# Projecting the first chunk of group 0's values among the third chunk's key steps

**Trace summary.** One profiled execution on the slowest core, in us unless ns is written; L12 is line 12 of the kernel. 1 busy time (PEld: TensorE's weight loads), 2 busy tenths in 40 slices (PEclk: granted clock), 3 DMA queues, 4 the chain that ended last, 5 costly groups with the idle time before them and its releaser, 6 DMA issues.

```text
span 628.2 us, 9729 instructions; the slowest of 8 cores (624.4 to 628.2 us)
## 1 busy us (share of the span) xinstructions
PE 586.0 (93%) x3482; PEld 475.2 (76%) x3482; DVE 397.2 (63%) x964; ACT 241.7 (38%) x574; POOL 193.0 (31%) x205
## 2 busy tenths in 40 slices
PE   0579799999999999999999999999999999999994
PEld 0256566888878887888788878887888788878773
DVE  3887855478748865786578757615651565145867
ACT  0666754260235114511343155314540454045800
POOL 0157373071016301540136012600270028013830
PEclk9969989999999999999999999999999999999998
DMA  7999202020202111120203020201020202015701
GB/s 219 325 300 298 83 2 67 1 84 2 83 2 74 44 54 49 47 72 18 85 17 101 18 69 0 68 1 69 0 68 1 68 2 68 0 34 181 256 1 67
DMA packets 22864, 47.11 MB, mean 75 GB/s; under 512 B 2336, under 2 KB 6688, under 8 KB 22816
## 3 DMA queue, kind: packets, MB, share of 16 engines
q1 hardware_dynamic: 22816, 46.48, 23.3%
HBM read 45.42 MB, written 1.05 MB: 74 GB/s over the span
## 4 chain that ended last, share of the span: by engine, by line
PE 84%; SPq 4%; POOL 4%; DVE 3%; DMA 2%; ACT 2%; issue 1%; DVEq 0%; POOLq 0%
PE proj L1472 20%; PE proj L1474 19%; PE proj L1473 19%; PE st L1566 6%; PE po L1614 3%; SPq L554 2%; PE misc L1598 2%; DMA w_ada_sb<-in_w_ada 2%; PE po L1620 2%; PE st L1405 2%; POOL acc_den L680 1%; POOL late_hi_r L685 1%; PE proj L1501 1%; PE po L1591 1%; PE proj L1503 1%
## 5 line engine op out<-in xcount | busy, mean ns | idle before, releaser
L1472 PE MATMUL proj<-h_hi,w_hi 128*128 128x512 f32 (+1 forms) x608 | 241.6, 397 | 0.0
L1474 PE MATMUL proj<-h_hi,w_lo 128*128 128x512 f32 (+1 forms) x608 | 224.6, 369 | 0.0
L1473 PE MATMUL proj<-h_lo,w_hi 128*128 128x512 f32 (+1 forms) x608 | 224.5, 369 | 0.0
L1472 PEld LDWEIGHTS proj<-h_hi,w_hi 128*128 128x128 f32 x608 | 114.6, 188 | 21.7 <-issue 5.5
L1474 PEld LDWEIGHTS proj<-h_hi,w_lo 128*128 128x128 f32 x608 | 114.5, 188 | 20.1
L1473 PEld LDWEIGHTS proj<-h_lo,w_hi 128*128 128x128 f32 x608 | 114.9, 189 | 14.9 <-issue 0.7
L643 POOL TENSOR_TENSOR w_lo<-w_raw,w_hi 128x512 fp32r<-128x512 f32 x32 | 40.4, 1285 | 254.5 <-ACT w_hi L719 229.7
L680 POOL TENSOR_TENSOR acc_den<-scores,acc_den 128x448 f32<-128x448 f32 (+6 forms) x104 | 83.5, 802 | 14.9
L741 ACT ACTIVATE k_t<-proj 128x512 f32<-128x512 f32 x32 | 19.1, 596 | 145.2 <-PE proj L1474 141.5
L1152 DVE TENSOR_TENSOR st<-st,table 128x32 f32<-128x32 f32 (+1 forms) x128 | 26.5, 207 | 53.2 <-PE st L1566 52.9
L987 DVE TENSOR_TENSOR w_lo<-w_raw,w_hi 128x512 fp32r<-128x512 f32 x32 | 26.7, 875 | 47.9 <-ACT w_hi L719 47.9
(11 more groups left out here) (212 smaller groups left out, 781.9 us busy)
## 6 DMA issues: line engine op xcount, KB each, us to landing
w_raw<-in_w_blocks SPq DMA_DIRECT2D x32, 512.0 KB, 4.0
w_ada_sb<-in_w_ada SPq DMA_DIRECT2D x32, 256.0 KB, 12.0
early_hi<-in_x SPq DMA_DIRECT2D x8, 512.0 KB, 11.8
y_t<-in_w_gate SPq DMA_DIRECT2D x16, 256.0 KB, 3.2
late_lo<-in_x SPq DMA_DIRECT2D x4, 512.0 KB, 9.5
late_hi<-in_w_out SPq DMA_DIRECT2D x4, 512.0 KB, 6.5
late_lo<-in_w_out SPq DMA_DIRECT2D x4, 512.0 KB, 7.9
y_t<-in_x SPq DMA_DIRECT2D x2, 512.0 KB, 11.8
```

Of the source, the lines that this page charges most:

```text
L1472: pe.matmul(out_ap, w_hi[:, hi_slot(b), k, :], hi, start=(k == 0), stop=False)
L1473: pe.matmul(out_ap, w_hi[:, hi_slot(b), k, :], lo, start=False, stop=False)
L1474: ins = pe.matmul(out_ap, w_lo[:, b % 3, k, :], hi, start=False, stop=(k == KT - 1))
```

**Timings so far.**

| what | before |
|---|---|
| time, median of 3 | 628.94 us (628.31 to 629.34) |
| the profiled execution: time, span of its slowest core | 630.1 us, 628.2 us |
| spans of the 8 cores | 624.4 to 628.2 us |
| granted TensorE clock by core | 0.981 to 0.988 |
| TensorE busy | 586.0 us (93%) |
| VectorE, ScalarE, GpSimd busy | 397.2, 241.7, 193.0 us |
| a half of a weight block: high part on ScalarE, low part on GpSimd | 627 ns, 1285 ns (means) |
| group 1's first scores on the chain that ended last | 168.06 us |

**Reference program.**

```python
ada = silu(c) @ w_ada + b_ada
shift, scale, gate = split(ada, 3)
h = layernorm(x) * (1 + scale) + shift
proj = h @ w_in                      # 1024 x 4104
aq, ak, av, ag, bq, bk, bv, bg, bf = split(proj)
ya = diff_attention(aq, ak, av, rel_bias, lam) * silu(ag)         # 4 heads, chunk-causal
log_f = log_sigmoid(bf + b_forget)
yb = forgetting_attention(bq, bk, bv, log_f) * silu(bg)           # 8 heads, causal
y = concat(ya, yb) @ w_out
x = layernorm_affine(2 ** 0.25 * x + gate * y, ln_g, ln_b)
```

**Patch.** Group 0's first chunk of values becomes the third projection job. Its 8 k-steps run two by two ahead of the first four key steps of the third chunk. Its high weights get a place of their own (`first_v`, in the memory of `y_t`), made by ScalarE after the third chunk's deviation is started; their low part is made by GpSimd behind `norm_ready` 3, not by VectorE. The block is loaded earlier, the query block later. The fourth chunk's first forget logits go behind key step 6. In group 0 the value chunks 1 to 3 are left; VectorE makes the low part of the next keys before subtracting the maxima, and the gate, running sums and decay columns before mixing the maps; all 16 value products go between the steps of one key chunk.

```diff
-    for ch in range(NC):
-        jobs.append(("K", 0, ch))
-    jobs.append(("Q", 0, 0))
+    jobs += [("K", 0, 0), ("K", 0, 1), ("V", 0, 0), ("K", 0, 2), ("K", 0, 3), ("Q", 0, 0)]
...
-    uses = [("ZT", 0, pair) for pair in range(NC // 2)]
+    uses = [("ZT", 0, 0), ("VT", 0, 0), ("ZT", 0, 1)]
...
-        return 0 if kind == "V" else 1
+        return 2 if kind == "V" else 1
...
+            first_v = shared.enter_context(nc.sbuf_tensor("first_v", [P, GROUPS // 4, KT, P], F32R))
...
+        def hi_of(b):
+
+            return w_hi[:, hi_slot(b)] if hi_slot(b) < 2 else first_v[:, 0]
...
+        def split_rank(b):
+
+            return (0, 2, 1)[b] if b < 3 else b
+
         def w_lo_on_dve(b):
 
-            return b > 0 and (b % 2 == 0 or b == 1)
+            return b > 0 and b != 2 and (b % 2 == 0 or b == 1)
...
             load_x(2)
+            load_block(2)
             sp.dma_start(sel_sb[:, :, :], selectors.rearrange("b (a n) -> b a n", a=NEAR // SEL)).then_inc(sel_in, 16)
...
-            load_block(1)
-
             sp.wait_ge(ada_rows, 1)
             sp.wait_ge(ada_acc, PIECES * KT)
             load_x(3)
+            load_block(1)
...
             for t in range(NC * KT):
+                if t == PAIRED:
+                    pool.wait_ge(norm_ready, 3)
+                    split_lo(2)
                 if not lo_on_dve(t):
                     split_h(t)
...
             inverse_deviation(2)
+            take_k(0, 0)
+            split_hi(2)
             normalize(2, range(TPC))
-            take_k(0, 0)
+            take_k(0, 1)
...
-                    take_k(0, ch - 1)
                     if ch == 2:
                         take_z(0)
+                    else:
+                        take_k(0, 2)
...
+                if ch == 2 and k == KT - 3:
+                    take_v(0, 0)
...
-            split_hi(2)
             take_q(0)
...
-                take_v(g, 0)
+                    take_v(g, 0)
+                else:
+                    take_v(0, 1)
+                    split_hi(block_of("K", 1))
...
+                if ch == 3 and k == 3:
+                    take_v(0, 0)
             split_w_lo(1)
             lambdas()
             bias_tables()
-            split_w_lo(2)
             take_z(1)
...
-                take_v(g, 0)
+                take_v(g, 0 if g else 1)
                 take_max(g)
+                if g == 0:
+                    split_w_lo(block_of("K", 1))
...
-                split_w_lo(block_of("K", g + 1))
+                if g:
+                    split_w_lo(block_of("K", g + 1))
                 take_v(g, 3)
                 if g == 0:
                     log_forget()
+                    silu_gate(0)
+                    take_running_sums()
+                    decay_columns()
...
-                if g == 0:
-                    take_running_sums()
                 if kinds[g] == "A":
                     mix_maps(g)
-                silu_gate(g)
+                if g:
+                    silu_gate(g)
...
-                if g == 0:
-                    decay_columns()
                 finish_group(g)
...
+                if ch == 2 and k < KT // 2:
+                    project("V", 0, 0, steps=range(2 * k, 2 * k + 2))
+                if ch == 3 and k == 1:
+                    turn_v(0, 0)
                 key_products(t)
-                if k % LANES == LANES - 1:
+                if (ch, k) == (NC - 1, KT - 2):
+                    forget_logits(ch, 0)
+                if k % LANES == LANES - 1 and (ch, k) != (NC - 1, LANES - 1):
                     forget_logits(ch, k // LANES)
...
+                ahead = 0 if g else 1
                 if g:
                     project("V", g, 0, before=lambda k: score_step(g, k))
                 else:
-                    project("V", g, 0, between=lambda k: score_step(g, k))
-                project("V", g, 1, before=lambda k: score_step(g, KT + k))
-                turn_v(g, 0)
+                    project("V", g, 1, between=lambda k: score_step(g, k))
+                project("V", g, 1 + ahead, before=lambda k: score_step(g, KT + k))
+                turn_v(g, ahead)
...
-                project("V", g, 2, between=maxima)
-                turn_v(g, 1)
-                project("V", g, 3, between=lambda k: turn_v(g, 2) if k == 4 else None)
+                project("V", g, 2 + ahead, between=maxima)
+                turn_v(g, 1 + ahead)
+                if g:
+                    project("V", g, 3, between=lambda k: turn_v(g, 2) if k == 4 else None)
...
-                if kinds[g] == "A":
+                if g == 0:
+                    project("K", 1, 0)
+                    project("K", 1, 1, between=lambda k: running_sums() if k == 2 else None)
+                    spread_sum(0)
+                    project("K", 1, 2)
+                    project("Q", 1)
+
+                    def two_values(k):
+                        values(0, 2 * k)
+                        values(0, 2 * k + 1)
+
+                    project("K", 1, 3, between=two_values)
+                elif kinds[g] == "A":
...
-                    if g == 0:
-                        running_sums()
```

More of the change, by code:

```diff
@@ L99, in projection_jobs @@
     jobs = []
-    for ch in range(NC):
-        jobs.append(("K", 0, ch))
-    jobs.append(("Q", 0, 0))
+    jobs += [("K", 0, 0), ("K", 0, 1), ("V", 0, 0), ("K", 0, 2), ("K", 0, 3), ("Q", 0, 0)]
     for g in range(GROUPS - 1):
-        jobs += [("V", g, ch) for ch in range(NC)] + [("G", g, 0)]
+        jobs += [("V", g, ch) for ch in range(0 if g else 1, NC)] + [("G", g, 0)]
         jobs += [("K", g + 1, ch) for ch in range(NC - 1)] + [("Q", g + 1, 0), ("K", g + 1, NC - 1)]
@@ L110, in misc_uses @@
 def misc_uses():
-    uses = [("ZT", 0, pair) for pair in range(NC // 2)]
+    uses = [("ZT", 0, 0), ("VT", 0, 0), ("ZT", 0, 1)]
     for g in range(GROUPS):
-        uses.append(("VT", g, 0))
+        if g:
+            uses.append(("VT", g, 0))
         if 1 <= g <= A_HEADS:
@@ L214, in build @@
         v_t = sb("v_t", [P, 2, CH])
+        with ExitStack() as shared:
+            first_v = shared.enter_context(nc.sbuf_tensor("first_v", [P, GROUPS // 4, KT, P], F32R))
         y_t = sb("y_t", [P, GROUPS, NQ])
@@ L581, in load_gate @@
                 sp.dma_start(gate_w, w_gate[k, :, half * CH:(half + 1) * CH]).then_inc(gate_w_in, 16)
-            for b in range(2, 7):
+            for b in range(3, 7):
                 load_block(b)
@@ L641, in split_lo @@
                     ks = w_part(part)
-                    pool.wait_ge(w_hi_done, 2 * b + part + 1)
-                    pool.tensor_tensor(w_lo[:, b % 3, ks], w_raw[:, b % 3, ks], w_hi[:, hi_slot(b), ks].bitcast(F32), ALU.subtract).then_inc(w_ready_p, 1)
+                    pool.wait_ge(w_hi_done, 2 * split_rank(b) + part + 1)
+                    pool.tensor_tensor(w_lo[:, b % 3, ks], w_raw[:, b % 3, ks], hi_of(b)[:, ks].bitcast(F32), ALU.subtract).then_inc(w_ready_p, 1)
             def split_h(t):
@@ L718, in split_hi @@
                 for part in range(2):
-                    act.activation(w_hi[:, hi_slot(b), w_part(part)], w_raw[:, b % 3, w_part(part)], ACT.Copy).then_inc(w_hi_done, 1)
+                    act.activation(hi_of(b)[:, w_part(part)], w_raw[:, b % 3, w_part(part)], ACT.Copy).then_inc(w_hi_done, 1)
             def modulate(t):
@@ L869, in _ @@
                     split_hi(block_of("G", g))
-                take_v(g, 0)
+                    take_v(g, 0)
+                else:
+                    take_v(0, 1)
+                    split_hi(block_of("K", 1))
                 for t in range(FIRST_TILES, NTT):
                     take_scores(g, t)
-                take_v(g, 1)
+                take_v(g, 1 if g else 2)
                 if 1 <= g <= A_HEADS:
@@ L876, in _ @@
                 exponentials(g, range(2))
-                take_v(g, 2)
+                take_v(g, 2 if g else 3)
                 exponentials(g, range(2, 10))
-                take_v(g, 3)
-                split_hi(block_of("K", g + 1))
+                if g:
+                    take_v(g, 3)
+                    split_hi(block_of("K", g + 1))
                 exponentials(g, range(10, NTT))
@@ L985, in split_w_lo @@
                     ks = w_part(part)
-                    dve.wait_ge(w_hi_done, 2 * b + part + 1)
-                    dve.tensor_tensor(w_lo[:, b % 3, ks], w_raw[:, b % 3, ks], w_hi[:, hi_slot(b), ks].bitcast(F32), ALU.subtract).then_inc(w_ready_d, 1)
+                    dve.wait_ge(w_hi_done, 2 * split_rank(b) + part + 1)
+                    dve.tensor_tensor(w_lo[:, b % 3, ks], w_raw[:, b % 3, ks], hi_of(b)[:, ks].bitcast(F32), ALU.subtract).then_inc(w_ready_d, 1)
             dve.wait_ge(c_exp, 1)
@@ L1062, in _, with take_v @@
                 half_stats(3, n)
+            def take_v(g, ch):
+                u = use("VT", g, ch)
+                dve.wait_ge(misc_done, u + 1)
```

(26 more changed lines are left out.)

**Estimate beforehand.** TensorE was taken to bound the kernel from the first scores on, waiting ahead of them; -5.5 - 0.9 + 0.5 + 1.2 = -4.7 us gave 624.2 us, with 8 chances in 10 for 621.2 to 627.2 us.

**Effect.** New time over old: 0.9918, so faster.

The changed kernel takes 623.38 us (623.16 to 623.89) where the kernel before takes 629.14 us beside it (628.31 to 630.41): a ratio of 0.9918, with a 95% interval of 0.9906 to 0.9931. It is faster by 0.8%.

A forecast was written before the change was run, and what follows sets the result against it.

The forecast's parts named there:

- The chunk was priced at 5.5 us: Full part, from the first scores on: taking 24 value products out saves 8 x 0.69 = 5.5 us.
- room for it: Prefix: some 3 us of TensorE idle time can hold the chunk; third chunk's key steps end unchanged, within 1 us.
- a clock that no longer falls: Prefix, around 79 us: denser work lifts the 0.50 clock and gives back about the rest of the chunk's 5.5 us.
- The forget logits moved behind a later key step: Behind the last but one key step they fill most of TensorE's 1.34 us wait for the last tile: 0.9 us gained.
- normalization beside GpSimd: Prefix: ScalarE's weight copies and GpSimd's two subtractions may slow VectorE's normalization; 0.5 us allowed.
- I take 1.2 us of new waits: Group 0: matrix work shrinks by 5.5 us, vector work does not, so 1.2 us of new waits come back.
- VectorE's slack: Group 0, before group 1's first scores: 5 us of slack become about none.
- the moved decay columns: Group 0: 3 us of decay columns now go ahead of the low part of group 1's values on VectorE.
- -0.4 us was reckoned: Prefix: key steps end where they did, forget logits give 0.9 us, slower normalization costs 0.5 us.

**Why the time came out as predicted, and which terms did not.**

The kernel became 0.8% faster, 623.38 us beside 629.14 us; 624.2 us was predicted, with a range of 621.2 to 627.2 us. The main cause is the one that the prediction named: the 24 products of one chunk of values left the part in which TensorE hardly pauses (from the first scores to the end, with 1.3 to 1.8 us of waits in all before the change) and were done in the prefix, where it waited for normalized tiles. From the first scores to the end the kernel takes 519.0 us, before 524.4 us. With this chunk alone put back, and every other part of the change kept, it took 629.04 us, as much as before (ratio 1.0008, 0.9998 to 1.0019). Point by point, with the prefix measured from the third chunk's deviation (the end of its statistics on VectorE) to the first scores:

- The chunk was priced at 5.5 us, its eight steps at their full spacing. That was right: the way from the first scores to group 1's first scores is 64.1 us before and 58.5 us after.
- The prefix was said to have room for it, 3 us in waits and the rest by a clock that no longer falls. Right: the same products added to the kernel before, with their result unused, made it 0.2% faster (0.9980, 0.9969 to 0.9991). In the kernel before, seven of eight cores fell to half clock (0.50) after waits of TensorE for tiles, mostly between 74 and 84 us of the span, and needed 39.3 to 40.5 us for the prefix; the core that stayed at 1.00 there needed 38.1 us. With the added products all eight stayed at 1.00 and needed 38.6 us. This agrees with the Trainium skill's page TensorE: Matmul & The Clock Gate (Part 1, What's actually happening): the default state of TensorE is throttled, and activity releases the throttle.
- The forget logits moved behind a later key step were to give 0.9 us and give 0.6: with them put back, the prefix grew from 40.5 to 41.1 us. They filled the last wait of 1.34 us, but the two key steps ahead of them (a key step is the three products of one tile) now come 1.05 and 1.24 us after the one before, where 0.69 us is the spacing without a wait.
- VectorE was to lose 0.5 us of normalization beside GpSimd, and lost about 0.8. Its two instructions took 2.48 us with GpSimd's subtractions beside them, and 1.53 us once GpSimd waited for their end; the prefix fell by 0.8 us. All of the loss was in the second one, 1.76 us for 0.81 us, which ended 0.55 us after GpSimd's first subtraction. The Trainium skill's page SBUF — State Buffer (SBUF: two separate sides) says that VectorE, in some of its instructions, and GpSimd share a pair of ports by an exclusive lock: the one that starts first has it for its whole instruction, and the other blocks. The trace agrees: VectorE's first instruction, ahead of GpSimd by 0.16 us, lost nothing, and GpSimd's first lost 0.50 us beside it.
- Not foreseen at all: ScalarE's copy of the projected values. It stood 1.2 us waiting for TensorE's transposed logits, and the modulation of the next tile stood behind it, so that the seventh key step came 1.1 us late. With the copy one tile later the prefix fell by 1.1 us and the time from 623.38 to 622.00 us.
- The step that failed is "I take 1.2 us of new waits" in group 0. There were none: the way to group 1's first scores shrank by the chunk's whole worth, and in the changed kernel TensorE waits nowhere in it for over 0.15 us, on any core. VectorE's slack did shrink as reckoned: the low part of group 1's values was done 4.9 us ahead of group 1's first scores before the change and 0.7 us ahead of them after it. But its product comes only behind these scores, so that 2.4 us were left, and VectorE took up the scores 1.2 us after their start in both kernels. I had put the moved decay columns on VectorE's chain at their full length. The new order does them, with the gate, while VectorE would wait for TensorE's sums: with the gate and the decay columns put back behind that place, VectorE waited 3.85 us there, had the low part no earlier (0.8 us ahead of the scores), and took up group 1's scores 3.4 us after their start; TensorE waited 1.06 us, and the way from the first scores to the end grew by 0.7 us. The low part of the next keys stands likewise in the wait for the spread maxima, 2.95 us before the change; that this helps was read from the trace and not tried alone.

The sum was near by luck, because two errors cancel: 1.2 us of waits in group 0 that did not come, and some 1.3 us in the prefix, where -0.4 us was reckoned and +0.9 us measured. The measured terms of the prefix are +0.5 for the products, -1.5 for the clock, -0.6 for the logits, +0.8 for the split weights and +1.1 for the copy, in all +0.3 us if they add up. Of the 0.6 us that are left, four transposes of the moved values would be most: the key step behind them starts 0.79 us after the transposes of x ahead of it, elsewhere 0.35 us. That share was read, not tried.

The two stretches together shrink by 4.5 us, the times by 0.8%, about 5.2 us. What is between them would lie ahead of the deviation, where cores and profiles differ by 3 us whatever the kernel, or in the time being that of the slowest core, whose prefix before was among the two longest (40.4 us beside a median of 39.6 us); this was not told apart.

**What to carry to other kernels.**

Work that has to be done anyway is cheapest where its engine waits for another, and if the clock falls in that wait, the work may give time back even there: add it first as products that nobody reads, and see what the stretch does. What the moved work brings with it was dearer here than the products themselves: 0.8 us for the split of its weights and 1.1 us for its copy, against 0.5 us. The copy took 0.60 us, but it waited 1.2 us ahead of work that the next step needed, and moving it behind that work was all it took. Before counting new waits at the place that work was taken from, look which waits of the feeding engine the new order can fill.

**What the runs showed of the hardware.**

Unused products shortened an execution: with 24 products more, the prefix took 1.0 us less at the median core, where the clock stayed at 1.00 on all cores. The kernel before, in one execution, fell to half clock on seven cores, for stretches of different length, and not on the eighth, with the same program and, on six of the seven, the same waits of 0.45 to 1.3 us up to there.

Fifteen dependent additions of 128 x 8 on VectorE took 2.99 us in the kernel before and 4.39 us in the changed one, where they run at another time. In the changed kernel the first two of them took 0.54 and 1.20 us and the others 0.17 us each, much the same on all eight cores; two subtractions of 128 x 512 on GpSimd were under way, and each of the two long additions ended 0.02 us after one of these. With the additions back at their old time, where GpSimd was idle, they took 2.98 us. So a small instruction of VectorE waited here for nearly the whole of a long one of GpSimd.
